# A two-layer hybrid trunk on one core: half of item 2's third down piece loaded ahead, the last gate's first unit loaded behind the experts, and the last embedding's up products moved into items 4 and 6

## The chip, the core and the metric

One core of one Trainium2 chip runs the whole forward pass in one launch. The metric is the device time of one execution in microseconds (us); the kernel before takes 1494.27 us, the median of three runs.

## The reference, cut to what matters

256 tokens of width 1024 pass two layers. Each has two token mixers, a channel mixer (dense in layer 0, two of eight experts in layer 1) and a gated embedding. All of it is float32. What the change touches is the end of layer 1:

```python
def moe_swiglu(h, w_router, wg, wu, wd):
    ...
    gates = jnp.sum(jax.nn.one_hot(top_idx, N_EXPERTS, dtype=jnp.float32) * w[..., None], axis=1)

    def expert(acc, xs):
        g_e, wg_e, wu_e, wd_e = xs
        return acc + g_e[:, None].astype(t.dtype) * swiglu(t, wg_e, wu_e, wd_e), None
...
            x = x + moe_swiglu(h2, w_router[j], w_moe_gate[j], w_moe_up[j], w_moe_down[j])

        gate_p = jax.nn.sigmoid(rms_norm(x, g_ple[i]) @ w_ple_gate[i])
        x = x + gate_p * (p[i].astype(x.dtype) @ w_ple_up[i])
```

Of the last two lines, `p[i] @ w_ple_up[i]` depends on the inputs alone and can be computed at any time; `gate_p` needs the sum over all experts.

## The kernel before, in words

**Layer 0 and the mixers** (up to about 631 us) read each weight unit of 128 x 2048 floats (1 MB) into one of six `raw` slots, split it into a high part (ScalarE, `w_hi`) and a low part (VectorE, `w_lo`), and multiply three times.

**The experts** (from about 636 to 1459 us) are run as items. An item is one expert with up to 96 tokens (a big item) or 64 tokens (a small one). Here there are eight: items 1, 3, 5 and 7 are big, items 2, 4, 6 and 8 small. In the code an item's number counted from 0 is `turn`. Every item streams the expert's three matrices once, 44 MB, as 24 pieces: eight gate pieces and eight up pieces of 128 x 3584 floats (1792 KB), then eight down pieces, alternately of 4 rows (2048 KB) and 3 rows (1536 KB) to a partition. Pieces live in `ring` and, the first of each kind, in `arena_spot`. The products take the weights as the moving operand straight from there, in float32.

**The order of loads** is the order in which SP issues them on its one queue, which all 16 DMA engines serve in turn. SP waits on `pieces_used`, which TensorE raises behind every piece, until the place that a load overwrites is free (`BEHIND`, `BEHIND_BEFORE`), and then issues it with `load_expert` (L598). Some loads of the first two items have places of their own, so that they can go out earlier: item 1's first up piece goes to `first_up` (L610), and item 2's first two down pieces to `second_down` (L629) and `second_down_more` (L630), issued when TensorE has finished item 1's first up piece. The first of the four units of the last embedding's gate weights goes to `first_end` (L611), right behind `first_up`. The other three units go to `arena_spot` behind the last item's pieces (L650): units 2 and 3 as soon as the last item's first down piece is used, unit 4 once `w_lo` of unit 2 is made.

**An item on TensorE** is `item` (L2207): gate products, up products, `flip_act` (transposes of the activations), the down products piece by piece, then for all but the last item `gather_next` (the next item's tokens) and two `spread_tile` (this item's rows added into `x`). In the last item `ple_up_half` (L2121) stands behind four of the down pieces: it multiplies `p_whole` with `up_weights` for one tile of 128 tokens and one half of the columns.

**ScalarE in the last item** does in this order: the two silus; `take_ple_up` for both tiles (L926, PSUM to `normed`); `high_of(0)`, which makes `w_hi` of the first gate unit (L992); `take_y` (L958), which scales the item's result and so starts the final sum; `high_of(1)` and `high_of(2)` (L992); then `hT_hi` of the last norm (L765), which the gate products need. VectorE makes `w_lo` (L1652) and adds the last rows into `x` (L1660).

**The tail**: the gate products run unit by unit, then a sigmoid, the product with the up result, the addition and the store for each quarter of the output.

Of the kernel before, what the change touches and what calls it, by code (L numbers as in the profile page):

```python
# [33 lines left out]
ALU = mybir.AluOpType  # L34
# [27 lines left out]
def build_trunk(nc, x_in, p_in, lb_logits, g_mix, w_in, q_norm, k_norm, sinks, hgrn_norm, w_pa, w_pb, w_o,  # L62
# [136 lines left out]
    SECOND_AHEAD = (DOWN0, DOWN0 + 1)  # L199
    BY_GROUP = (3, 2)  # L200
# [16 lines left out]
    SPREAD_COUNT = [1, 3, 2, 4]  # L217
    P_BANK = [4, 7]
# [12 lines left out]
    with ExitStack() as ctx:  # L231
# [3 lines left out]
        def sem(name):  # L235
            return ctx.enter_context(nc.semaphore(name))
# [16 lines left out]
        first_end = nc.alloc_sbuf_tensor_at("first_end", [P, UNIT], F32, offset=nc.sbuf_base - 4 * UNIT)  # L253
        innerT = [a[:, :].rearrange("p (k t) -> p k t", k=4) for a in inner]
# [26 lines left out]
        ple_up = normed  # L281
# [139 lines left out]
        second_down_filled = [sem(f"second_down{n}_filled") for n in range(2)]  # L421
# [132 lines left out]
        def _(sp):  # L554
# [56 lines left out]
            sp.dma_start(end_raw(0).rearrange("p (k n) -> p k n", n=D), PLE_UNITS[1][0]).then_inc(first_end_filled, 16)  # L611
# [18 lines left out]
            sp.dma_start(second_down_more.rearrange("p (r n) -> p r n", n=D), second[DOWN0 + 1]).then_inc(second_down_filled[1], 16)  # L630
            for n in range(DOWN0 + 1, ITEM_PIECES):
                sp.wait_ge(pieces_used, BEHIND[n] + 1)
                load_expert(n, first[n])
            for n, source in enumerate(second):
                if n not in SECOND_AHEAD:
                    sp.wait_ge(pieces_used, ITEM_PIECES + BEHIND[n] + 1 if n in BEHIND else BEHIND_BEFORE[n] + 1)
                    load_expert(n, source)
            with sp.Fori(1, later_items) as t:
                e = sp.value_load(item_expert_i[0:1, bass.ds(t + 1, 1)], min_val=0, max_val=EXPERTS - 1)
                for n, source in enumerate(chosen_pieces(e)):  # L640
# [4 lines left out]
                    load_expert(n, source)  # L645
            sp.wait_ge(pieces_used, later_items * ITEM_PIECES + (DOWN0 + 1))
# [91 lines left out]
        def _(act_e):  # L738
# [189 lines left out]
            def experts():  # L928
# [38 lines left out]
                with act_e.Fori(0, PAIRS - 1) as t:  # L967
# [4 lines left out]
                    item(SMALL, small)  # L972
                    take_y(SMALL, small)
# [20 lines left out]
                for t in range(TILES):  # L994
                    take_ple_up(t)
# [10 lines left out]
            def embedding(layer):  # L1006
# [16 lines left out]
                else:  # L1023
                    for piece, (t, half) in enumerate(PIECES):
# [4 lines left out]
                        nc.scalar.activation(ple_gate[:, t, half * BANK:(half + 1) * BANK], banks(2 * t + half), ACT.Sigmoid,  # L1029
# [58 lines left out]
        def _(dve):  # L1088
# [591 lines left out]
            def embedding(layer):  # L1680
# [10 lines left out]
                for piece, (t, half) in enumerate(PIECES):  # L1691
# [12 lines left out]
                    link(nc.vector.tensor_tensor(ple_gate[:, t, cols], ple_gate[:, t, cols], up, ALU.mult))  # L1704
                    nc.vector.tensor_tensor(x[:, t, cols], x[:, t, cols], ple_gate[:, t, cols], ALU.add).then_inc(x_updated, 1)
# [42 lines left out]
        def _(pe):  # L1748
# [372 lines left out]
            def ple_up_half(t, half):  # L2121

                p_cols = p_whole.rearrange("p (k t) -> p k t", k=PLE // P)
                if t and half == 0:
                    pe.wait_ge(ple_up_taken, t)
# [54 lines left out]
            def experts():  # L2180
# [24 lines left out]
                ple_up_behind = {1: (0, 0), 2: (0, 1), 3: (1, 0), 4: (1, 1)}  # L2205

# [170 lines left out]
```

## Time and profile before

| what | value |
|---|---|
| time, median of 3 runs | 1494.27 us (1493.28 to 1494.91) |
| span of the profiled execution, first to last instruction | 1492.4 us |
| the median's distance from that span (what lies around it, and the difference between runs) | 1.9 us |
| TensorE busy, share of the span | 1462.7 us, 98% |
| VectorE, ScalarE, GpSimd busy | 517.5, 393.3, 37.4 us |
| read from HBM | 465.70 MB, 313 GB/s over the span |
| DMA engines' share, by fortieths of the span, from the middle to the last but one | 0.9 or more each |

A busy TensorE is not a TensorE at its peak, since a product that runs and one that is limited by its neighbour look alike. For a load the queue's own rows give the time of issue and the time from issue to landing; the sum of both is when the data can be used.

### The profile page before, as it was taken

The page shows a single profiled execution, that of the slowest core. Times are in us where ns is not written, and L with a number is a line of the kernel's source. Part 1 is how long each engine was busy: PE and PEld are TensorE (multiplying, and loading weights), DVE is VectorE, ACT ScalarE, POOL GpSimd, SP SyncE. Part 2 cuts the span into 40 slices and gives each one's busy share as a digit, 9 for nine tenths or more (in the row PEclk, how much of TensorE's full clock was granted, in tenths as well). Part 3 has the DMA queues.
Part 4 walks back from the last instruction along what each step waited for, and adds up shares of the span by engine and source line. Part 5 has one row for each costly group of instructions (what it writes and reads, how often), then busy time and mean ns, then how long its engine had stood idle before and what let it go on. Part 6 is the DMA issues. An engine that isn't in the chain of part 4 may idle for free.

```text
span 1492.4 us, 26547 instructions
## 1 busy us (share of the span) xinstructions
PE 1462.7 (98%) x12030; PEld 936.4 (63%) x12030; DVE 517.5 (35%) x717; ACT 393.3 (26%) x462; POOL 37.4 (3%) x49
## 2 busy tenths in 40 slices
PE   9999999999999999999999999998999998999997
PEld 7888888888888888743654445643447533347335
DVE  7885754454457876630111101101101111010014
ACT  6576554434455665410000000000000000000014
POOL 0100000000000100020000000000000000000000
PEclk9999999999999999999999999999999999999999
DMA  9544555555455454799999999999999999999991
GB/s 343 187 139 164 168 197 192 191 182 196 170 186 188 144 162 171 290 364 426 402 414 427 426 426 421 410 427 427 426 426 421 420 428 425 426 427 406 425 418 71
DMA packets 78711, 468.57 MB, mean 314 GB/s; under 512 B 6588, under 2 KB 10316, under 8 KB 54028
## 3 DMA queue, kind: packets, MB, share of 16 engines
q1 hardware_dynamic: 77804, 465.92, 78.6%
q8 instruction: 94, 1.54, 0.4%
q0 software_dynamic: 624, 0.74, 0.2%
q10 hardware_dynamic: 176, 0.27, 0.1%
q14 instruction: 13, 0.11, 0.0%
HBM read 465.70 MB, written 1.07 MB: 313 GB/s over the span
## 4 chain that ended last, share of the span: by engine, by line
PE 88%; DMA 6%; DVE 4%; issue 1%; ACT 1%; SPq 0%; DVEq 0%; ACTq 0%
PE ps L1768 50%; PE ps L1756 11%; PE ps L1758 11%; PE ps L1757 11%; DMA ring<-in_w_moe_down 4%; DMA ring<-in_w_moe_up 1%; PE ps L1765 1%; PE ps L1763 1%; PE ps L1764 1%; PE ps L1771 1%; DMA raw<-in_w_in 1%; DVE x L1616 1%; DVE arena L1629 0%; PE ps L2094 0%; DVE w_lo L1104 0%
## 5 line engine op out<-in xcount | busy, mean ns | idle before, releaser
L1768 PE MATMUL ps<-ring,arena 128*32 128x448 f32 (+3 forms) x6260 | 636.6, 485 | 10.6 <-DMA ring<-in_w_moe_down 10.0
L1768 PEld LDWEIGHTS ps<-ring,arena 128*32 128x32 f32 (+1 forms) x6260 | 288.8, 116 | 353.5 <-issue 298.1
L1104 DVE TENSOR_TENSOR w_lo<-raw,w_hi 128x2048 fp32r<-128x2048 f32 x99 | 226.2, 2291 | 125.1 <-ACT w_hi L749 124.9
L1756 PE MATMUL ps<-w_hi,hT_hi 128*128 128x512 f32 (+1 forms) x640 | 250.1, 391 | 3.5 <-DVE hT_lo L1186 1.4
L1758 PE MATMUL ps<-w_hi,hT_lo 128*128 128x512 f32 (+1 forms) x640 | 246.0, 384 | 0.0
L1757 PE MATMUL ps<-w_lo,hT_hi 128*128 128x512 f32 (+1 forms) x640 | 245.8, 384 | 0.0
L749 ACT ACTIVATE w_hi<-raw 128x2048 fp32r<-128x2048 f32 x99 | 189.3, 1915 | 110.6 <-PE ps L1758 105.1
L1629 DVE TENSOR_TENSOR arena<-arena,ps 128x896 f32<-128x896 f32 x20 | 21.8, 1088 | 416.0 <-PE ps L1768 416.0
L1768 PE MATMUL ps<-arena 128*32 128x32 f32 (+9 forms) x2156 | 138.6, 344 | 6.3 <-DVE arena L1585 2.9
L1756 PEld LDWEIGHTS ps<-w_hi,hT_hi 128*128 128x128 f32 x640 | 120.3, 188 | 28.7 <-issue 3.2
L1758 PEld LDWEIGHTS ps<-w_hi,hT_lo 128*128 128x128 f32 x640 | 120.3, 188 | 24.3
L1757 PEld LDWEIGHTS ps<-w_lo,hT_hi 128*128 128x128 f32 x640 | 120.4, 188 | 22.4
L1768 PEld LDWEIGHTS ps<-arena 128*32 128x32 f32 (+5 forms) x2156 | 75.8, 125 | 61.8 <-issue 47.8
L1483 DVE COPY arena<-ps 128x384 f32<-128x384 f32 (+1 forms) x8 | 4.1, 508 | 243.0 <-PE ps L1768 243.0
L956 ACT ACTIVATE arena<-ps,gate_now 128x256 f32<-128x256 f32 x12 | 4.8, 472 | 300.9 <-PE ps L1768 300.9
L948 ACT ACTIVATE arena<-ps 128x896 f32<-128x896 f32 x20 | 18.4, 918 | 241.0 <-PE ps L1768 241.0
L1756 PE MATMUL ps<-w_hi,inner_hi 128*128 128x512 f32 x136 | 53.2, 391 | 0.0
L1758 PE MATMUL ps<-w_hi,inner_lo 128*128 128x512 f32 x136 | 53.0, 390 | 0.0
L1757 PE MATMUL ps<-w_lo,inner_hi 128*128 128x512 f32 x136 | 52.9, 389 | 0.0
L958 ACT ACTIVATE arena<-ps,gate_now 128x512 f32<-128x512 f32 x4 | 2.8, 688 | 171.7 <-PE ps L1768 171.7
L1768 PEld LDWEIGHTS ps<-arena,normed 128*128 128x128 f32 (+1 forms) x352 | 33.2, 177 | 5.0 <-issue 5.0
L1768 PE MATMUL ps<-arena,normed 128*128 128x96 f32 (+2 forms) x352 | 35.0, 263 | 0.0
(310 smaller groups left out, 899.2 us busy)
## 6 DMA issues: line engine op xcount, KB each, us to landing
ring<-in_w_moe_gate SPq DMA_DIRECT2D x56, 1792.0 KB, 15.8
ring<-in_w_moe_up SPq DMA_DIRECT2D x56, 1792.0 KB, 18.5
ring<-in_w_moe_down SPq DMA_DIRECT2D x24, 2048.0 KB, 22.9
ring<-in_w_moe_down SPq DMA_DIRECT2D x31, 1536.0 KB, 22.0
raw<-in_w_in SPq DMA_DIRECT2D x37, 1024.0 KB, 6.9
raw<-in_w_dense_gate SPq DMA_DIRECT2D x14, 1024.0 KB, 5.1
raw<-in_w_dense_up SPq DMA_DIRECT2D x14, 1024.0 KB, 5.1
raw<-in_w_dense_down SPq DMA_DIRECT2D x14, 1024.0 KB, 4.8
```

The lines of the kernel that those rows point to most:

```text
L749: nc.scalar.activation(w_hi[:, n % SLOTS, :], raw[:, raw_at(n), :], ACT.Copy).then_inc(high_ready, 1)
L948: nc.scalar.activation(group_act(b), group_ps(b), ACT.Silu).then_inc(silu_ready, 1)
L1104: nc.vector.tensor_tensor(w_lo[:, n % SLOTS, :], raw[:, raw_at(n), :], w_hi[:, n % SLOTS, :].bitcast(F32), ALU.subtract).then_inc(low_read ...
L1616: nc.vector.tensor_tensor(xv, xv, ps[:, 4 * t:4 * t + used, 0:D // used], ALU.add).then_inc(tile_added, 1)
L1629: nc.vector.tensor_tensor(group_act(b), group_act(b), group_ps(b), ALU.mult).then_inc(item_act_ready, 1)
L1756: nc.tensor.matmul(o, x_parts[0][x_cols], parts[0], start=first, stop=False)
L1757: nc.tensor.matmul(o, x_parts[0][x_cols], parts[1], start=False, stop=False)
L1758: return nc.tensor.matmul(o, x_parts[1][x_cols], parts[0], start=False, stop=last)
L1763: nc.tensor.matmul(o, x_parts[0][x_cols], parts[0], start=first, stop=False)
L1764: nc.tensor.matmul(o, x_parts[0][x_cols], parts[1], start=False, stop=False)
L1765: return nc.tensor.matmul(o, x_parts[1][x_cols], parts[0], start=False, stop=last)
L1768: return nc.tensor.matmul(o, lhsT, rhs, start=start, stop=stop, skip_group_check=second_in_bank)
```

## The change

Three things are moved, with the memory that they need.

1. The load of the last gate's first unit into `first_end` moves on SP's queue from behind `first_up` to behind all expert pieces. The place is the same.
2. In the memory so freed (`second_down_half`, the same addresses) the first two rows of item 2's third down piece, 1 MB, are loaded ahead, right behind `second_down_more`. In that piece's usual place in the queue only its other two rows are loaded.
3. The last embedding's up products leave item 8. Tile 0 is computed in item 4 and tile 1 in item 6, one half behind the second down piece and one behind the fourth; TensorE then waits for ScalarE's copy before it reuses those banks. The copy goes to `toks` in place of `normed` (which the later items still read), and the last gate's sigmoid to `last_gate`, the former place of `up_weights`. ScalarE's loop over the pairs of items is written out, since two of the three passes now hold one copy more.

```diff
+    SECOND_HALVED = DOWN0 + 2
+    ROWS_AHEAD = UNIT // D
...
+    PLE_UP_PAIR = (1, 2)
+    PLE_UP_BEHIND = {1: 0, 3: 1}
...
+        second_down_half = nc.alloc_sbuf_tensor_at("second_down_half", [P, UNIT], F32, offset=nc.sbuf_base - 4 * UNIT)
...
-        ple_up = normed
+        ple_up = toks[:, 0:2048].rearrange("p (t n) -> p t n", t=TILES)
+        last_gate = arena[:, 8704:8704 + UNIT].rearrange("p (t n) -> p t n", t=TILES)
...
             sp.dma_start(first_up[:, :], first[UP0]).then_inc(spot_filled[UP0 % SPOTS], 16)
-            sp.dma_start(end_raw(0).rearrange("p (k n) -> p k n", n=D), PLE_UNITS[1][0]).then_inc(first_end_filled, 16)
...
             sp.dma_start(second_down_more.rearrange("p (r n) -> p r n", n=D), second[DOWN0 + 1]).then_inc(second_down_filled[1], 16)
+            sp.dma_start(second_down_half[:, :].rearrange("p (r n) -> p r n", n=D), second[SECOND_HALVED][:, 0:ROWS_AHEAD, :]).then_inc(
+                second_down_filled[2], 16)
...
-                    load_expert(n, source)
+                    if n == SECOND_HALVED:
+                        sp.dma_start(expert_mem[n][:, ROWS_AHEAD:, :], source[:, ROWS_AHEAD:, :]).then_inc(spot_filled[n % SPOTS], 16)
+                    else:
+                        load_expert(n, source)
...
                     load_expert(n, source)
+            sp.dma_start(end_raw(0).rearrange("p (k n) -> p k n", n=D), PLE_UNITS[1][0]).then_inc(first_end_filled, 16)
             sp.wait_ge(pieces_used, later_items * ITEM_PIECES + (DOWN0 + 1))
...
-                with act_e.Fori(0, PAIRS - 1) as t:
+                for t in range(PAIRS - 1):
...
                     item(SMALL, small)
+                    if t in PLE_UP_PAIR:
+                        take_ple_up(PLE_UP_PAIR.index(t))
                     take_y(SMALL, small)
...
-                for t in range(TILES):
-                    take_ple_up(t)
                 high_of(0)
                 take_y(SMALL, final)
...
                     for u in range(1, 2 * QUARTERS):
                         wait_filled(DOWN0 + u)
                         down_products(u, range(groups)).then_inc(pieces_used, 1)
-                        if not next_rows and u in ple_up_behind:
-                            ple_up_half(*ple_up_behind[u])
+                        if up_tile is not None and u in PLE_UP_BEHIND:
+                            ple_up_half(up_tile, PLE_UP_BEHIND[u])
+                    if up_tile is not None:
+                        pe.wait_ge(ple_up_taken, up_tile + 1)
```

On SP's queue, in item 1, before the change (`first_end` is the last gate's first unit; `second_down` and the arena row of 3072 behind it are item 2's first two down pieces):

```order
L611 DMA first_end<-in_w_ple_gate 128x2x1024
L598 DMA ring<-in_w_moe_up 128x3584 x7
L598 DMA arena<-in_w_moe_down 128x4096
L626 TENSOR_LOAD n_items_i
L626 ISA x2
L627 TENSOR_LOAD item_expert_i
L627 ISA x2
L629 ISA
L629 DMA second_down<-in_w_moe_down 128x4096
L630 ISA
L630 DMA arena<-in_w_moe_down 128x3072
L598 DMA ring<-in_w_moe_down 128x3072
```

and after it:

```order
L604 DMA ring<-in_w_moe_up 128x3584 x7
L604 DMA arena<-in_w_moe_down 128x4096
L632 TENSOR_LOAD n_items_i
L632 ISA x2
L633 TENSOR_LOAD item_expert_i
L633 ISA x2
L635 ISA
L635 DMA second_down<-in_w_moe_down 128x4096
L636 ISA
L636 DMA arena<-in_w_moe_down 128x3072
L637 ISA
L637 DMA second_down_half<-in_w_moe_down 128x2048
```

The row on `first_end` has gone from its head, and one row of 2048 floats to a partition, `second_down_half`, stands new ahead of item 1's second down piece.

On the same queue, at the end of the last item, before the change:

```order
L598 ISA
L598 DMA ring<-in_w_moe_down 128x3072
L638 REGISTER_ALU
L638 COMPARE_AND_BRANCH
L646 ISA
L650 DMA arena<-in_w_ple_gate 128x2x1024 x3
L654 DMA trunk_out<-x 128x512 x4
```

and after it:

```order
L604 DMA ring<-in_w_moe_down 128x3072
L649 REGISTER_ALU
L649 COMPARE_AND_BRANCH
L657 DMA first_end<-in_w_ple_gate 128x2x1024
L658 ISA
L662 DMA arena<-in_w_ple_gate 128x2x1024 x3
L666 DMA trunk_out<-x 128x512 x4
```

The row on `first_end` now stands behind the last expert piece and ahead of the other three units.

On TensorE, in the last item's down products before the change (rows with `p_tok` are the up products; the trace has two records for each of these instructions):

```order
L2280 REGISTER_ALU
L1768 MATMUL ps<-arena 64x512 x8
L1768 MATMUL ps<-ring,arena 64x512 x6
L1768 MATMUL ps<-arena,p_tok 32x512 x8
L2218 REGISTER_ALU
L1768 MATMUL ps<-ring,arena 64x512 x8
L1768 MATMUL ps<-arena,p_tok 32x512 x8
L1768 MATMUL ps<-ring,arena 64x512 x6
L1768 MATMUL ps<-arena,p_tok 32x512 x8
L1768 MATMUL ps<-ring,arena 64x512 x8
L1768 MATMUL ps<-arena,p_tok 32x512 x8
L1768 MATMUL ps<-ring,arena 64x512 x20
```

and in item 4 after the change (the rows with `ident` are the transposes of the activations, the last two `gather_next` and `spread_tile`):

```order
L2261 MATMUL ps<-ident,arena 128x128 x14
L1781 MATMUL ps<-arena 64x512 x8
L1781 MATMUL ps<-ring,arena 64x512 x6
L1781 MATMUL ps<-arena,p_tok 32x512 x8
L1781 MATMUL ps<-ring,arena 64x512 x14
L1781 MATMUL ps<-arena,p_tok 32x512 x8
L1781 MATMUL ps<-ring,arena 64x512 x28
L1781 MATMUL ps<-arena,normed 128x96 x16
L1781 MATMUL ps<-arena 128x512 x4
```

The four rows with `p_tok` have left the last item, whose down pieces now follow each other directly; two of them stand behind the second and the fourth down piece of item 4, and item 6 has the same rows.

## Rows read from the trace of the kernel before

**Rows 1.** Chain of waits, last item to the last norm: start us, us, what

```profile
1426.41 32.30 PE ps L1768 x176
...
1459.39 3.70 ACT w_hi L992 x2
1463.09 0.76 ACT hT_hi L765 x2
```

**Rows 2.** SP's timeline: issue of the last down piece and of gate unit 3

```profile
1424.15 0.33 SPq L598 DMA_DIRECT2D ring<-in_w_moe_down  x1
...
1430.52 0.48 SPq L650 DMA_DIRECT2D arena<-in_w_ple_gate  x1
```

**Rows 3.** DMA issues, the two loads of rows 2: count, KB, us from issue to landing

```profile
ring<-in_w_moe_down SPq DMA_DIRECT2D x1, 1536.0 KB, 30.9
...
arena<-in_w_ple_gate SPq DMA_DIRECT2D x1, 1024.0 KB, 29.5
```

**Rows 4.** Groups by form, TensorE: the up products of the last embedding

```profile
L1768 PE MATMUL ps<-arena,p_tok 128*32 128x512 f32 x64 | 7.7, 598 | 0.0
```

**Rows 5.** TensorE's timeline, last item: one down piece of three rows

```profile
1439.86 2.80 PE L1768 MATMUL ps<-ring,arena 128*64 128x512 f32 x12
```

**Rows 6.** TensorE's waits, 1000 to 1042 (item 4) and 1205 to 1252 (item 6)

```profile
PE ps L1768 <- DMA ring<-in_w_moe_down: 4.2, 2, 2.1
...
PE ps L1768 <- DMA ring<-in_w_moe_down: 5.8, 3, 2.1
```

**Rows 7.** Busy time by stretch; at the row's end TensorE's clock, DMA share, GB/s

```profile
647.50:649.50 2.00, 2.00 (x28) 0.76 (x24) 1.41 (x6) 0.00 (x0) 1.81 (x3) 1.00 0.13 42
...
768.00:930.00 162.00, 160.48 (x1431) 76.61 (x1431) 16.25 (x31) 7.06 (x8) 0.00 (x0) 1.00 1.01 426
...
951.00:1455.00 504.00, 489.87 (x4460) 232.58 (x4452) 51.66 (x100) 23.38 (x32) 0.00 (x0) 0.99 1.00 423
...
1033.90:1037.30 3.40, 3.40 (x10) 0.98 (x8) 0.00 (x0) 0.00 (x0) 0.00 (x0) 0.50 0.99 419
```

**Rows 8.** SP's timeline: seven issues, items 1, 2, 4 and 5

```profile
631.52 0.44 SPq L611 DMA_DIRECT2D first_end<-in_w_ple_gate  x1
648.85 0.33 SPq L598 DMA_DIRECT2D ring<-in_w_moe_up  x1
...
720.88 0.34 SPq L598 DMA_DIRECT2D arena<-in_w_moe_gate  x1
...
761.83 0.33 SPq L598 DMA_DIRECT2D arena<-in_w_moe_up  x1
...
962.05 0.33 SPq L598 DMA_DIRECT2D arena<-in_w_moe_up  x1
...
1060.99 0.33 SPq L598 DMA_DIRECT2D ring<-in_w_moe_up  x1
...
1065.51 0.33 SPq L598 DMA_DIRECT2D ring<-in_w_moe_up  x1
```

**Rows 9.** DMA issues: the last six loads of rows 8, in that order

```profile
ring<-in_w_moe_up SPq DMA_DIRECT2D x1, 1792.0 KB, 8.4
...
arena<-in_w_moe_gate SPq DMA_DIRECT2D x1, 1792.0 KB, 12.2
...
arena<-in_w_moe_up SPq DMA_DIRECT2D x1, 1792.0 KB, 9.8
...
arena<-in_w_moe_up SPq DMA_DIRECT2D x1, 1792.0 KB, 10.3
...
ring<-in_w_moe_up SPq DMA_DIRECT2D x1, 1792.0 KB, 22.9
...
ring<-in_w_moe_up SPq DMA_DIRECT2D x1, 1792.0 KB, 24.3
```

**Rows 10.** ScalarE's timeline, last item: `high_of(0)` and `take_y`

```profile
1450.93 1.90 ACT L992 ACTIVATE w_hi<-first_end 128x2048 fp32r<-128x2048 f32 x1
...
1458.81 0.69 ACT L958 ACTIVATE arena<-ps,gate_now 128x512 f32<-128x512 f32 x1 [5.97 <-PE ps L1768]
```

More of the change, by code:

```diff
@@ L420, in build_trunk @@
         first_end_filled = sem("first_end_filled")
-        second_down_filled = [sem(f"second_down{n}_filled") for n in range(2)]
+        second_down_filled = [sem(f"second_down{n}_filled") for n in range(3)]
         up_weights_filled = sem("up_weights_filled")
@@ L1028, in embedding @@
                             act_e.wait_ge(units_used, base + GATE_UNITS)
-                        nc.scalar.activation(ple_gate[:, t, half * BANK:(half + 1) * BANK], banks(2 * t + half), ACT.Sigmoid,
+                        nc.scalar.activation(last_gate[:, t, half * BANK:(half + 1) * BANK], banks(2 * t + half), ACT.Sigmoid,
                                              scale=rstd[:, t:t + 1]).then_inc(ple_gate_ready, 1)
@@ L1703, in embedding @@
                         up = banks(4 + 2 * t + half)
-                    link(nc.vector.tensor_tensor(ple_gate[:, t, cols], ple_gate[:, t, cols], up, ALU.mult))
-                    nc.vector.tensor_tensor(x[:, t, cols], x[:, t, cols], ple_gate[:, t, cols], ALU.add).then_inc(x_updated, 1)
+                    gate = last_gate if layer else ple_gate
+                    link(nc.vector.tensor_tensor(gate[:, t, cols], gate[:, t, cols], up, ALU.mult))
+                    nc.vector.tensor_tensor(x[:, t, cols], x[:, t, cols], gate[:, t, cols], ALU.add).then_inc(x_updated, 1)
             def first_low_part(part):
@@ L2211, in item @@
                     is_first, is_second = turn == 0, turn == 1
+                    up_tile = PLE_UP_PAIR.index(turn // 2) if not big and turn < TAIL and turn // 2 in PLE_UP_PAIR else None
                     def wait_filled(piece):
@@ L2216, in wait_filled @@
                         else:
+                            if is_second and piece == SECOND_HALVED:
+                                pe.wait_ge(second_down_filled[2], 16)
                             elsewhere = 16 if turn > 1 and piece % SPOTS in [n % SPOTS for n in SECOND_AHEAD] else 0
@@ L2259, in down_products @@
                                 weights = (second_down_more if u else second_down)[:, j * D:(j + 1) * D]
+                            elif is_second and DOWN0 + u == SECOND_HALVED and j < ROWS_AHEAD:
+                                weights = second_down_half[:, j * D:(j + 1) * D]
                             else:
```

8 lines of the change are left out of this document (3 added, 5 removed).

## The prediction

> **What bounds the kernel now.** Start at the end, with the chain of waits. In the last item it lies on TensorE without a break from 1426.4 us for 32.3 us, to 1458.7, then on ScalarE's two `w_hi` copies to 1463.1 and the norm's `hT_hi` behind them [rows 1]. A reader could stop here and call the end bound by TensorE. The loads say otherwise: the last down piece was issued at 1424.15 and landed 30.9 us later, at 1455.05 [rows 2, 3]. A piece of three rows takes about 2.7 us [rows 5], so TensorE began it at 1456.0, one microsecond after it could. Next, the stretches: from 951 to 1455 the 16 DMA engines are busy throughout, at 423 GB/s [rows 7], and TensorE waits for down pieces in items 4 and 6, 4.2 and 5.8 us [rows 6]. So from item 4 on the time is set by when the queue delivers the last piece; TensorE's work has to fit beside that. I call that landing L, and ask of each part how far it moves L, or the distance from L to the end.
>
> **The up products.** The last item loses 64 matmul records, 7.7 us [rows 4], and the pieces that it then waits for land when they land. What is left is L plus one piece: TensorE ends at about L + 2.9, against L + 3.7 now. Items 4 and 6 take 3.85 us each. Item 4 waits 4.2 us now, and behind its second wait the clock stands at 0.50, its lower level of 1.2 GHz, for 3.4 us [rows 6, 7], which costs 1.7 more. Covering 3.85 of these 5.9 delays nothing, nor in item 6 with its 5.8. If that cover went, because pieces come earlier, the items would end earlier all the same. The new wait for ScalarE's copies stands before `gather_next`, with four down pieces (some 12 us) between the last up product and it; ScalarE has nothing else there. I count nothing. Of the four SP issues touched each takes 0.3 to 0.5 us [rows 2, 8], on an engine that mostly waits.
>
> **The first unit's old place.** It is issued at 631.5 [rows 8]. If its 1.05 MB delayed what follows, taking it away would give 2.5 us at 423 GB/s. But the next piece can be issued only when TensorE frees it, at 648.85 [rows 8], and from 647.5 to 649.5 the DMA engines are 0.13 busy [rows 7]: they had finished the unit and stood idle. The load was free, and its removal moves L by nothing. Bounds: 0 and 2.5; I take 0.
>
> **The half piece ahead.** It puts 2.5 us of bytes in front of the rest of item 1's down pieces and item 2's gate pieces, and takes 2.5 us out of item 2's third down piece. On a queue that is never empty this is neutral. But it is empty at times in between. From the landing of item 2's first gate piece (720.88 + 12.2 = 733.1) to that of its first up piece (761.83 + 9.8 = 771.6) eight pieces of 1.835 MB take 38.5 us [rows 8, 9]; at the 426 GB/s of the stretch behind them [rows 7] they would take 34.5. Four microseconds are lost, since SP issues there only as TensorE's down products free places. With 2.5 us more waiting in front the queue should not run dry there. Not all of the four come back: also on a full queue a step of 1.5 us turns up now and then, as between the pieces issued at 1060.99 and 1065.51, which land at 1083.9 and 1089.8, 5.9 us apart instead of 4.3 [rows 8, 9], and one such step falls in this stretch by my reading of the landings. I take 4.0 - 1.5 = 2.5; bounds 0 and 4.0. The pieces in between come at worst 2.5 us later, in items without DMA waits, and a delay of TensorE there is swallowed by item 4's waits.
>
> **Is it kept?** An earlier stream meets item 4's gate pieces, which are released by a TensorE that has not become earlier. The tightest is the first up piece of item 4, issued at 962.05, landed 10.3 us later; on an empty queue the piece issued at 648.85 took 8.4 [rows 8, 9]. So only 1.9 us of advance is sure there, and up to 0.6 may be given back. From item 5 on TensorE runs earlier too. I take L earlier by 2.3.
>
> **The tail.** The first gate unit now comes behind the last piece, so the three units land at L + 2.5, L + 5.0 and L + 7.5. Now units 2 and 3 are the only ones there, and the third is in at 1430.52 + 29.5 = 1460.0, which is L + 5.0 [rows 2, 3]. ScalarE takes them in program order: `high_of(0)` of 1.9 us [rows 10] from L + 2.5 to L + 4.4, and `take_y` behind it at L + 4.5, where it now starts at L + 3.8 (1458.81) [rows 10]; 0.6 us later `high_of(1)`, to L + 6.9; then `high_of(2)`, which must wait for its unit until L + 7.5 and ends at L + 9.3. The norm's `hT_hi` follows there, and now stands at L + 8.0 (1463.09) [rows 1]. From there on nothing changes. Cost: 1.3 us; the bounds are 0.7 (only `take_y` late) and 2.5 (all of one unit). That ScalarE copies nothing else in the last item any more gives no time, since it waits for the units.
>
> **Sum.** 2.3 earlier, 1.3 later: 1.0 us less. Against the span of 1492.4 this is 1491.4; on the median of the runs, 1.9 us above that span, 1494.27 - 1.0 = **1493.3 us**. About 0.2%, or 3.0 us, is what a measurement of this kernel can tell from no change; the forecast lies within it.
>
> **A rule against the change.** In item 4 the row shows the clock at 0.50 for 3.4 us, after TensorE had waited for two down pieces [rows 6, 7]. The last item, stripped of its up products, would wait in the same way, for its 4-row pieces. The Trainium skill's page TensorE: Matmul & The Clock Gate, section HAM oscillation, says that bursts of matmuls parted by waits for DMA start at the halved clock and lose time at each. The trace agrees for items 4 and 6. On the down pieces it costs nothing by my sum: TensorE would end 1.7 us later, near L + 4.5, when `take_y` is held by ScalarE anyway. If it falls in what follows, one more such stretch would make the sum 1495.0; that is a rival below.
>
> **Rivals.**
>
> *The tail waits and the queue gives nothing back.* Place: ScalarE's `high_of(0)` and `high_of(2)`, which stand on units that now queue behind the last piece. Price 1.3 us. It decides as soon as L moves by less than 1.3, as when item 4's shortage takes back what item 2 regained, or when the four microseconds were slow transfers rather than an empty queue. With L unmoved: 1494.27 + 1.3 = 1495.6, slower. For it: TensorE's release times there stay as they are. Against: the bytes in front of item 2's shortage are certain.
>
> *The clock falls in the tail.* The idle times of TensorE around the final sum grow by about a microsecond and follow waits of 2 us. One stretch of 3.4 us at 0.50 costs 1.7: 1493.3 + 1.7 = 1495.0. For it: item 4's row. Against: the gate products start behind work of their own, and in the tail now the clock stays up.
>
> *The first unit was not free.* Then 2.5 us come on top: 1490.8; with all four microseconds regained 1489.3. Against: the 0.13.
>
> *TensorE sets the end.* Then all 7.7 us go: 1486.6. For it: the unbroken chain in the last item. Against: the landing at 1455.05, one microsecond before its use.
>
> That the change doesn't do what it says is excluded for the order, which its rows show.
>
> **How the numbers follow.** Forecast 0.55, tail without regain 0.15, clock 0.13, first unit not free 0.13, TensorE 0.04. Faster by over 0.2%: 0.03 of the first (the full four microseconds), 0.09 of the fourth, all of the last, 0.16. Slower by over 0.2%: 0.02, 0.04 and 0.03 of the first three, where clock and lost regain meet, 0.09. Within: 0.75. The range goes from 1490.6, which takes in half of the first unit's case, to 1495.8, which takes in the tail without regain and the clock; the forecast's own range is 1492.0 to 1494.8.
>
> **What would show it.** Right: DMA still idle at 648 us; item 2's gate pieces landing at 4.3 us distance, without the lost four; the last down piece 2.3 us earlier against the span's start; TensorE in the last item waiting about 2 us for each piece of four rows; ScalarE's `take_y` directly behind `high_of(0)`, and `high_of(2)` begun when its unit lands. Wrong: a last piece that lands at 1455 as now (the regain failed), or by 1452 (more than the shortage came back); TensorE's last piece still beginning well behind its landing; a clock of 0.50 among the gate products; any wait of TensorE in item 2 or for ScalarE's copies in items 4 and 6.

## The result, and the profile after

The change makes the kernel slower by a little: 1496.65 us (median of 17 runs, 1494.74 to 1498.08) against 1493.95 for the kernel before on the same chip (17 runs, 1491.92 to 1494.99), a ratio of 1.0019 with the 95% interval [1.0013, 1.0025]. The forecast was 1493.3, its range ended at 1495.8. The profiled execution has a span of 1495.9, where before had 1492.4: 3.5 us to explain, in an execution a little longer than the median.

The chain of waits of the change, last item (start us, us, what):

```profile
1427.21 3.67 PE ps L1781 x16
...
1431.32 31.97 DMA arena<-in_w_ple_gate
1463.31 1.92 ACT w_hi L1006
```

Against [rows 1], TensorE's block of 32.3 us has gone from the chain. In its place stands a load: the last of the three units that now queue behind the experts, and behind it ScalarE's copy of that unit. SP's timeline and the DMA issues give the landings that matter:

```profile
1424.95 0.33 SPq L604 DMA_DIRECT2D ring<-in_w_moe_down  x1
1425.49 1.44 SPq L657 DMA_DIRECT2D first_end<-in_w_ple_gate  x1
```

```profile
ring<-in_w_moe_down SPq DMA_DIRECT2D x1, 1536.0 KB, 30.9
...
first_end<-in_w_ple_gate SPq DMA_DIRECT2D x1, 1024.0 KB, 32.8
```

The last down piece is there at 1424.95 + 30.9 = 1455.85, the first unit at 1458.3, and by the chain the third at 1431.32 + 31.97 = 1463.3: L, L + 2.5 and L + 7.5. L, the landing of the last down piece, is 0.8 later than the 1455.05 of [rows 2, 3], where it was to be 2.3 earlier.

From there, ScalarE's timeline:

```profile
1458.41 1.91 ACT L1006 ACTIVATE w_hi<-first_end 128x2048 fp32r<-128x2048 f32 x1 [58.89 <-DMA first_end<-in_w_ple_gate]
1460.22 0.68 ACT L970 ACTIVATE arena<-ps,gate_now 128x512 f32<-128x512 f32 x1
1460.89 1.91 ACT L1006 ACTIVATE w_hi<-arena 128x2048 fp32r<-128x2048 f32 x1
1463.31 1.92 ACT L1006 ACTIVATE w_hi<-arena 128x2048 fp32r<-128x2048 f32 x1 [0.50 <-DMA arena<-in_w_ple_gate]
1465.13 1.54 ACT L777 ACTIVATE hT_hi<-ps,params 128x256 fp32r<-128x256 f32 x4
```

`hT_hi` begins at L + 9.3, where it stood at L + 8.0 [rows 1]: the tail's 1.3 us. VectorE has a part in it that the prediction did not name. Its low part of the first unit used to be made during the down products; now it stands ahead of the sums of x:

```profile
1460.44 2.29 DVE L1664 TENSOR_TENSOR w_lo<-first_end,w_hi 128x2048 fp32r<-128x2048 f32 x1 [32.07 <-ACT w_hi L1006]
1462.65 1.88 DVE L1672 TENSOR_TENSOR x<-x,ps 128x512 f32<-128x512 f32 x3
```

Then TensorE, first its timeline and then two stretches of the windows (busy time and instructions of each engine, granted clock, DMA share, GB/s):

```profile
1463.98 1.09 PE L1784 MATMUL ps<-ident,x 128*128 128x128 f32 x8 [1.04 <-DVE x L1672]
1466.91 0.79 PE L1769 MATMUL ps<-w_hi,hT_hi 128*128 128x512 f32 x1 [1.83 <-DVE hT_lo L1198]
1467.50 0.63 PE L1770 MATMUL ps<-w_lo,hT_hi 128*128 128x512 f32 x1
1467.93 0.63 PE L1771 MATMUL ps<-w_hi,hT_lo 128*128 128x512 f32 x1
```

```profile
1452.98:1456.38 3.40, 3.40 (x10) 0.96 (x8) 0.00 (x0) 0.00 (x0) 0.00 (x0) 0.50 0.97 387
1466.60:1470.00 3.40, 3.09 (x7) 2.48 (x8) 3.40 (x5) 2.27 (x5) 0.22 (x1) 0.50 0.00 0
```

The clock falls to 1.2 GHz twice in the last item: once on the down pieces, where it hides behind the units' landings, and once where the gate products begin, which then come 0.43 apart and not 0.23. Before's profile has two such stretches as well, but in items 4 and 6 (0.50 from 1033.9 to 1037.3, 0.51 from 1242.1 to 1245.5), where TensorE waits for pieces anyway; with the up products there the change has 1.00 in both places (1020 to 1045, 1225 to 1255). From the first gate product to the end the change takes 1495.9 - 1466.9 = 29.0 us; the kernel before, with the clock up, took 27.6. So the 3.5 us between these two executions are 0.8 (L), 1.3 (from L to the first gate product) and 1.4 (the gate products). The 0.8 is less than L varies between executions, as the experiments show.

And L? The windows of the two stretches in which the queue may run short, first before, then the change:

```profile
720.00:735.00 15.00, 15.00 (x284) 10.97 (x280) 0.00 (x0) 0.00 (x0) 0.00 (x0) 1.00 0.97 390
735.00:750.00 15.00, 15.00 (x285) 10.92 (x280) 0.00 (x0) 0.00 (x0) 0.00 (x0) 1.00 0.99 403
930.00:975.00 45.00, 44.86 (x579) 29.34 (x573) 4.55 (x12) 1.59 (x4) 0.00 (x0) 1.00 0.99 408
```

```profile
720.00:735.00 15.00, 15.00 (x287) 10.94 (x280) 0.00 (x0) 0.00 (x0) 0.00 (x0) 1.00 1.01 424
735.00:750.00 15.00, 15.00 (x284) 10.96 (x280) 0.00 (x0) 0.00 (x0) 0.00 (x0) 1.00 1.01 423
930.00:975.00 45.00, 44.86 (x582) 29.48 (x576) 4.55 (x12) 1.59 (x4) 0.00 (x0) 1.00 0.98 392
```

Item 2's stretch is filled, as forecast: (424 - 390) x 15 + (423 - 403) x 15 is 0.81 MB, 1.9 us at 425 GB/s. Item 4's stretch loses (408 - 392) x 45 = 0.72 MB, 1.7 us. What was won at 720 was given back at 930.

### The profile page after: what moved, and what is told of

It is laid out like the page before. It is cut to its first block, busy times and chain, and to the rows that moved or that the text cites. A ratio compares the mean times of both kernels' runs of the same rounds, so it can differ in the third digit from the quotient of the medians.

```text
span 1495.9 us, 26517 instructions
## 1 busy us (share of the span) xinstructions
PE 1462.7 (98%) x12030; PEld 936.2 (63%) x12030; DVE 517.4 (35%) x717; ACT 390.5 (26%) x460; POOL 37.5 (3%) x49
## 4 chain that ended last, share of the span: by engine, by line
PE 85%; DMA 10%; DVE 4%; issue 1%; ACT 1%; SPq 0%; DVEq 0%; ACTq 0%
PE ps L1781 46%; PE ps L1769 11%; PE ps L1771 11%; PE ps L1770 11%; DMA ring<-in_w_moe_down 4%; DMA ring<-in_w_moe_up 3%; DMA arena<-in_w_ple_gate 2%; PE ps L1778 1%; PE ps L1776 1%; PE ps L1777 1%; PE ps L1784 1%; DMA raw<-in_w_in 1%; DVE x L1628 1%; DVE arena L1641 0%; PE ps L2107 0%
## 5 line engine op out<-in xcount | busy, mean ns | idle before, releaser
L1769 PEld LDWEIGHTS ps<-w_hi,hT_hi 128*128 128x128 f32 x640 | 120.7, 189 | 29.1 <-issue 3.2
L820 ACT ACTIVATE arena<-ps,rstd 128x512 f32<-128x512 f32 (+1 forms) x40 | 24.4, 662 | 36.3 <-PE ps L1771 36.3
```

The costliest lines, as they stand in the source:

```text
L820: nc.scalar.activation(dst(t), src, func, scale=rstd[:, t:t + 1]).then_inc(proj_taken, 1)
L1769: nc.tensor.matmul(o, x_parts[0][x_cols], parts[0], start=first, stop=False)
```

## The experiments

All times are medians of 11 runs, for the change and the kernel before of 17; each ratio is to runs of the kernel before on the same chip. "L to gate" goes from the landing of the last down piece to the first gate product, "gate to end" from there to the end of the span; both are of the one profiled execution, as is L.

| kernel | time | ratio | L | L to gate | gate to end |
|---|---|---|---|---|---|
| before | 1493.95 | 1 | 1455.0 | 9.8 | 27.6 |
| the change | 1496.65 | 1.0019 [1.0013, 1.0025] | 1455.8 | 11.1 | 29.0 |
| `e1_ups_alone` | 1493.36 | 1.0000 [0.9991, 1.0009] | 1453.3 | 10.4 | 27.6 |
| `e2_loads_alone` | 1496.26 | 1.0016 [1.0006, 1.0025] | 1453.7 | 11.1 | 30.3 |
| `e3_no_half` | 1496.29 | 1.0020 [1.0011, 1.0029] | 1453.7 | 12.7 | 29.1 |
| `e4_filler` | 1495.69 | 1.0014 [1.0005, 1.0023] | 1454.2 | 11.1 | 28.9 |
| `e5_item4_half` | 1494.79 | 1.0002 [0.9993, 1.0011] | 1452.7 | 12.1 | 29.0 |
| `e6_unit_mid` | 1494.01 | 0.9998 [0.9989, 1.0007] | 1453.8 | 9.8 | 29.0 |
| `e10_tail_order` | 1497.55 | 1.0022 [1.0013, 1.0031] | 1452.3 | 13.1 | 30.3 |
| `e11_tail_awake` | 1494.57 | 1.0005 [0.9996, 1.0014] | 1454.5 | 11.1 | 27.6 |
| `e13_half4_tail_awake` | 1492.44 | 0.9995 [0.9986, 1.0004] | 1452.4 | 11.5 | 27.6 |
| `e14_half4_awake_high` | 1491.72 | 0.9983 [0.9974, 0.9992] | 1453.6 | 10.7 | 27.6 |
| `e16_before_awake` | 1492.86 | 0.9994 [0.9985, 1.0003] | 1453.8 | 9.9 | 27.5 |

L of one execution is no measure of a gain of 1 us: the three kernels with the loads of before have 1455.0, 1453.3 and 1453.8, the five with the change's loads lie between 1452.3 and 1455.8. The next table takes a part of that out. It gives the landings against before's profile, counted from TensorE's end of item 1's first piece. Before is the latest of its group: the other kernels with its loads have the last piece 1.3 ahead of it, so the rows are to be compared with these too.

| loads | kernels | item 3's first piece | item 4's first up piece | last down piece |
|---|---|---|---|---|
| as before | `e1`, `e16` | 0.1, -0.2 | -1.8, -1.3 | -1.3, -1.3 |
| first unit late, no half piece | `e3` | 0.4 | -1.5 | -1.3 |
| of the change | change, `e2`, `e4`, `e10`, `e11` | -2.4, -2.7, -2.3, -2.6, -2.5 | 0.3, -1.0, -0.7, -1.2, -1.0 | 0.5, -1.0, -0.6, -2.3, 0.4 |
| first unit between the two places | `e6` | -0.2 | -0.8 | -1.2 |
| half of item 4's piece ahead too | `e5`, `e13`, `e14` | -1.6, -2.1, -2.0 | -0.5, -1.1, 0.1 | -2.6, -2.3, -2.5 |

**One part at a time.** `e1_ups_alone` keeps the loads of before and moves only the up products:

```diff
-    SECOND_HALVED = DOWN0 + 2
+    SECOND_HALVED = None
...
             sp.dma_start(first_up[:, :], first[UP0]).then_inc(spot_filled[UP0 % SPOTS], 16)
+            sp.dma_start(end_raw(0).rearrange("p (k n) -> p k n", n=D), PLE_UNITS[1][0]).then_inc(first_end_filled, 16)
...
-            sp.dma_start(second_down_half[:, :].rearrange("p (r n) -> p r n", n=D), second[SECOND_HALVED][:, 0:ROWS_AHEAD, :]).then_inc(
-                second_down_filled[2], 16)
...
-            sp.dma_start(end_raw(0).rearrange("p (k n) -> p k n", n=D), PLE_UNITS[1][0]).then_inc(first_end_filled, 16)
```

> Only the up products are moved (to items 4 and 6); the last gate's first unit is loaded early as before, no half piece ahead. Theory (the last item without its up products lets TensorE idle between pieces, and the halved clock that follows reaches the gate products): the last down piece lands as before, the clock row shows 0.50 twice from the last item on, time 0.9 to 1.7 us above before. Rival (the clock falls because the units behind the experts make the tail wait longer): with the units early again the gate products run at full clock, and since TensorE ends the last item 0.8 us sooner the time is about 0.8 us below before.

The ratio is 1.0000 and the gate products run at the full clock, as the rival said; its gain of 0.8 does not show. On the last down pieces the clock fell, TensorE ended them at L + 4.3 (before: L + 3.7), and the gate products begin 0.6 later behind L. By the time, the up products may stand in items 4 and 6 or in the last: a cost or a gain of more than 0.09% lies outside the interval.

`e2_loads_alone` moves only the loads; the up products stand in the last item:

```diff
-                        if up_tile is not None and u in PLE_UP_BEHIND:
-                            ple_up_half(up_tile, PLE_UP_BEHIND[u])
+                        if not next_rows and 1 <= u <= 4:
+                            if u == 3:
+                                pe.wait_ge(ple_up_taken, 1)
+                            ple_up_half((u - 1) // 2, (u - 1) % 2)
```

> Only the loads are changed (first unit behind the experts, half piece ahead); the up products stand in the last item as before. Theory: the last down piece lands within 0.5 us of before, the tail pays 1.3 us for the units, the clock stays at 1.00 to the end of the gate products; time 1.3 to 1.8 us above before, and about 1.7 below the changed kernel. Rival (late units make the clock fall): a stretch at 0.50 in the gate products all the same, time 3 us above before, as the changed kernel.

1.0016, and 30.3 us from the first gate product to the end: the loss lies in the loads, and the clock falls in the gate products though the last item has its up products. The theory missed on the clock; the rival had it.

`e3_no_half` is the change without the half piece:

```diff
-    SECOND_HALVED = DOWN0 + 2
+    SECOND_HALVED = None
...
-            sp.dma_start(second_down_half[:, :].rearrange("p (r n) -> p r n", n=D), second[SECOND_HALVED][:, 0:ROWS_AHEAD, :]).then_inc(
-                second_down_filled[2], 16)
```

> The changed kernel without the half piece ahead: item 2's third down piece is loaded whole in its usual place, the first unit still comes behind the experts. Theory (what the half piece gains in item 2 is lost again at item 4's gate and first up pieces, where the queue runs dry): the last down piece lands within 0.5 us of where the changed kernel has it, the time is within 0.5 us of the changed kernel. Rival (the gain is kept, and some other effect hides it): the last piece lands 2.4 us later than in the changed kernel, and the time is 2 us above it.

1.0020 against the change's 1.0019: the half piece changes nothing that shows. The second table shows why: without it item 3's first piece is not early, and yet the last piece lands as early as in the kernels that have it. Nor does the last piece land earlier than in `e1` and `e16`, which load the first unit in its old place (-1.3 in all three), so that place was free.

`e4_filler` is the change with four up products computed a second time in the last item, into banks that nobody reads:

```diff
+                        if not next_rows and 1 <= u <= 4:
+                            ple_up_half((u - 1) // 2, (u - 1) % 2, False)
```

> The changed kernel, with the four up products computed once more behind four down pieces of the last item; nothing reads the repeats. Theory (the missing up products let the clock fall): the clock row is 1.00 in the last item and in the gate products, time 1.7 us below the changed kernel. Rival (the tail's longer waits make it fall): the stretch at 0.50 in the gate products stays, time as the changed kernel.

1.0014, and in the profiled execution the clock falls in the gate products as in the change, 28.9 us from there to the end: the work beside the down pieces did not keep the clock in the tail. The median lies 1.0 below the change's, but the intervals overlap.

**Where the advance goes.** `e5_item4_half` uses the same half piece again for item 4:

```diff
+                    if halved and n == GATE0 + 1:
+                        sp.wait_ge(pieces_used, ITEM_PIECES + SECOND_HALVED + 1)
+                        sp.dma_start(second_down_half[:, :].rearrange("p (r n) -> p r n", n=D),
+                                     sources[SECOND_HALVED][:, 0:ROWS_AHEAD, :]).then_inc(second_down_filled[2], 16)
...
+            load_item(1, False)
+            load_item(2, True)
+            with sp.Fori(3, later_items) as t:
+                load_item(t, False)
```

> This is the change with the same half piece used twice: the first half of item 4's third down piece also goes to the free memory, issued ahead of item 4's second gate piece, once item 2 has read that memory. My theory now: the landings of the change were 2.4 us early from item 2's down pieces on and lost all of it at item 4's first up piece, whose issue TensorE fixes, because SP's queue had run empty ahead of it (6.6 us between two landings instead of 4.3). With 7.3 KB a partition more in the queue there, item 4's up pieces follow without that gap: the last down piece lands 2.0 to 2.7 us earlier than in the change, and the time is 1494.0 to 1494.8 where the change has 1496.65. Rival (the advance is lost to something that a load more in the queue doesn't fill): the up pieces and the last down piece land as in the change, within 0.7, and the time is 1496 to 1497.5.

The time is 1494.79 and the ratio 1.0002, at the top of what the theory gave; its interval ends below where the change's begins. L lies 3.1 us ahead of the change's in the two profiles. (The half piece is 8 KB to a partition, not the 7.3 of the expectation.) Its windows at items 2 and 4:

```profile
720.00:735.00 15.00, 15.00 (x286) 10.98 (x280) 0.00 (x0) 0.00 (x0) 0.00 (x0) 1.00 1.01 426
...
930.00:975.00 45.00, 44.86 (x582) 29.52 (x576) 4.55 (x12) 1.59 (x4) 0.00 (x0) 1.00 1.00 414
```

The second stretch moves 414 GB/s, with the first one still full; the five kernels with the change's loads move 392 to 401 there, those with before's loads 408 to 413. In all three kernels with this second half piece the last down piece lands 2.3 to 2.6 ahead of before's profile, and so 1.0 to 1.3 ahead of `e1`, `e16` and `e3`. So the stretch at 930 is a place where the change loses its advance; how much of the 2.5 us of the median is L, single profiles can't say. One detail of the expectation missed: the up pieces do not come early there, since the extra megabyte stands in front of them; the gain shows when the third down piece is half as long.

**What the tail costs.** `e6_unit_mid` has the up products in the last item and loads the first unit between its two places:

```diff
+            sp.wait_ge(pieces_used, ITEM_PIECES + SECOND_HALVED + 1)
+            sp.dma_start(end_raw(0).rearrange("p (k n) -> p k n", n=D), PLE_UNITS[1][0]).then_inc(first_end_filled, 16)
             with sp.Fori(1, later_items) as t:
...
-            sp.dma_start(end_raw(0).rearrange("p (k n) -> p k n", n=D), PLE_UNITS[1][0]).then_inc(first_end_filled, 16)
```

> This is the change with the up products back in the last item and the last gate's first unit loaded ahead of item 3's pieces, into the same memory, once TensorE has read the half piece there: between the two places that the unit had. Theory (the half piece brings the queue 2.4 us forward, a unit takes 2.5 us of it, and a tail whose first unit is long there keeps the clock): the last down piece lands within 1 us of before's, the tail is as before's (span less landing 37.3 to 38.0), no fall of the clock in the gate products, and the time is 1493.0 to 1494.3, before's. Rival (the half piece or the wait for it costs something by itself): 1495 or more, with the last landing 1.5 us or more late.

0.9998, and 9.8 us from L to the gate products, as before: with the unit there in time the tail's 1.3 us are gone, so it is the place behind the experts that costs them. On the clock the expectation missed. TensorE's timeline and the window at its gate products:

```profile
1461.06 1.09 PE L1785 MATMUL ps<-ident,x 128*128 128x128 f32 x8 [0.77 <-DVE x L1673]
1463.56 0.79 PE L1770 MATMUL ps<-w_hi,hT_hi 128*128 128x512 f32 x1 [1.40 <-DVE hT_lo L1199]
```

```profile
1463.50:1466.90 3.40, 3.35 (x8) 2.67 (x9) 3.40 (x4) 2.19 (x4) 0.48 (x1) 0.52 0.00 0
```

The waits of 0.77 and 1.40 are before's own, and the clock fell in this execution all the same. Late units are thus no condition for it; they may make it more frequent: without products in the waits it fell in the gate products in the profiles of all six kernels with late units, and in one of the three with the unit early (before, `e1`, `e6`). Two kernels with products in the waits show what the clock is worth. Both have

```diff
                 pe.wait_ge(spread_ready, tail + (TAIL + 1))
+                stay_awake(TRB, 3)
                 pe.wait_ge(y_ready, tail + (TAIL + 2))
...
+                stay_awake(TRB, 4)
                 flip_summed_x(0)
+                stay_awake(TRB, 7)
```

`e11_tail_awake` on the change:

> This is the change with 14 products of ones by ones put on TensorE, into a bank that nothing holds then, in the three waits between the last down piece and the gate products; nothing is left out. Theory (the gate products' half clock costs 1.7 us and comes from TensorE's waits in the tail): granted clock 1.0 in the first gate products, 0.23 us apart instead of 0.43, and 1494.7 to 1495.3. Rival (the clock's fall is set by something else, or what it costs is hidden behind the weights' low parts on VectorE): the gate products begin and end as in the change, 1496.2 to 1497.

`e16_before_awake` on the kernel before:

> The kernel before with the same 14 products of ones in TensorE's waits of the tail. Theory (the products help by the clock alone, and before had the full clock in the tail already): as before, within 0.5 us. Rival (the products help in another way too, or the clock falls in the tail of before in many executions): faster by 1 us or more. If the products delay the tail by themselves: slower by 0.5 to 1.5.

On the change they bring 0.14%, 2.1 us (1.0019 to 1.0005). TensorE's timeline and the window that answer to the rows of the change above:

```profile
1465.63 0.50 PE L1769 MATMUL ps<-w_hi,hT_hi 128*128 128x512 f32 x1 [0.27 <-DVE hT_lo L1198]
1465.97 0.40 PE L1770 MATMUL ps<-w_lo,hT_hi 128*128 128x512 f32 x1
1466.20 0.39 PE L1771 MATMUL ps<-w_hi,hT_lo 128*128 128x512 f32 x1
```

```profile
1465.60:1469.00 3.40, 3.37 (x19) 2.90 (x20) 3.40 (x4) 2.74 (x6) 0.51 (x1) 1.00 0.00 0
```

Clock 1.00, 0.23 us from product to product, 27.6 us to the end, and still 11.1 us from L to the gate: the clock has been taken out and the tail's waits are left. On before the median falls too, by 0.9, between theory and rival, though the interval [0.9985, 1.0003] takes in no change. The mean clocks of single executions point the same way: of 92 of the kernel before, the 33 with 0.998 or more took 1492.67 (median), the 27 with 0.996 or less 1494.75; of the change's 17, the 6 with 0.997 or more took 1495.5, the 11 others 1496.8. A mean clock counts every fall, wherever it lies: before's profile has 0.997 with its two in items 4 and 6, that of `e6` has 0.996 with the same two and a third in the gate products. That before loses its clock in the tail in a part of its executions fits this, but no profile of it shows it. With the products in both kernels the difference is 1.0005 against 0.9994, some 1.6 us: 1.3 of waits, and the rest within what L scatters. The other 1.2 of the change's 2.8 us go, by this difference, to the clock. The intervals leave each of these shares open by a microsecond or more.

`e10_tail_order` alters the order of the tail instead:

```diff
                 if n == 5:
                     high(range(0, 4))
+                    late_high[0](2)
...
                 high_of(1)
-                high_of(2)
+                late_high.append(high_of)
...
-                low_of(0)
-
                 def add_last(piece):
...
                 add_last(2)
+                low_of(0)
                 norm_low(5, PLE_GAIN + KD, range(0, 2))
```

> This is the change with two places altered in the tail: VectorE forms the low part of the last gate's first unit behind the first three sums of x and not ahead of them, and ScalarE forms the high part of the third unit behind the first four high parts of hT. Theory (the tail's waits follow from VectorE's 2.29 us low part ahead of the sums and ScalarE's 1.92 us high part ahead of hT, and with shorter waits the clock falls less): the gate products begin 8.3 to 9.0 us behind the last down piece instead of 11.1, and either all of them at the full clock (time 1493.5 to 1494.2) or the first ones still at the half (1495.0 to 1495.6). Rival (the landings of the units set the tail): begin as in the change, within 0.4, time 1496 to 1497.

It came out no better than the change (1.0022), which neither account had. In its profile L is early, TensorE has done the down products before the units are there and waits 2.32 us for `take_y`, and the clock falls twice from there on:

```profile
1457.46 3.56 PE L1783 MATMUL ps<-arena 64*128 64x512 f32 x8 [2.32 <-ACT arena L973]
1461.78 1.09 PE L1786 MATMUL ps<-ident,x 128*128 128x128 f32 x8 [0.77 <-DVE x L1673]
1465.37 0.79 PE L1771 MATMUL ps<-w_hi,hT_hi 128*128 128x512 f32 x1 [2.49 <-DVE hT_lo L1201]
```

The final sum takes 3.56 us and not 1.99, and the low part of the first unit, now behind the sums, holds up `hT_lo`: TensorE's wait for it grows from 1.83 to 2.49. What an order is worth can't be read while the clock moves.

**The parts together.** `e13_half4_tail_awake` has the edits of `e5`, `e10` and `e11`:

> The three edits together: half of item 4's third down piece ahead too, the two places of the tail's order, and the 14 products in TensorE's waits. If the three theories hold and add up, the last down piece lands 2.0 to 2.7 us earlier than in the change, the gate products begin 8.3 to 9.0 us behind it at the full clock, and the time is 1490.5 to 1492, below both kernels. If the landing doesn't move, 1493 to 1494.2; if neither moves, as the change.

1492.44, half a microsecond above the range for all three; the median is below both kernels, the interval takes in 1. The landing came early and the clock stayed up in the gate products as expected, but these began 11.5 us behind L: the new order missed. `e14_half4_awake_high` has the same without VectorE's part of it:

> The kernel of the three edits together with VectorE's order put back (the first unit's low part ahead of the sums): half of item 4's third down piece ahead, the third unit's high part behind hT's first four on ScalarE, and the 14 products. With the last down piece landing 2.5 us ahead of the change's, VectorE is free for the low part before the first sum, so that it delays the sums by 0.5 and no longer stands 1.5 us ahead of hT's low parts: the gate products begin 0.5 to 1.3 us sooner behind the end of the down products than in the three edits together, and the time is 1491.0 to 1492.2. Rival (the order on VectorE makes no difference, or the sums' delay costs as much): 1492.3 to 1493.5.

1491.72, ratio 0.9983 [0.9974, 0.9992]: the one version whose interval lies below before, by 2.0 us in the medians on the same chip. Against before with the same 14 products (`e16`, 1492.86) the intervals overlap. Its TensorE and its window, of an execution that was the longest of the eleven:

```profile
1458.76 1.99 PE L1798 MATMUL ps<-arena 64*128 64x512 f32 x8 [1.49 <-ACT arena L987]
1460.68 1.16 PE L1798 MATMUL ps<-ones 128*128 128x128 f32 x8
1461.80 1.09 PE L1801 MATMUL ps<-ident,x 128*128 128x128 f32 x8
1462.72 1.73 PE L1798 MATMUL ps<-ones 128*128 128x128 f32 x14
1464.29 0.50 PE L1786 MATMUL ps<-w_hi,hT_hi 128*128 128x512 f32 x1
```

```profile
1464.20:1467.60 3.40, 3.40 (x21) 2.87 (x20) 3.40 (x5) 3.40 (x4) 0.00 (x0) 1.00 0.00 0
```

The products of ones shorten the waits, and the gate products follow at the full clock. The time lies in the expected range. Of the reason given for it, the measure was badly chosen: from TensorE's end of the down products to the gate products it took 7.9 us here and 7.2 in `e13`, because `e14`'s TensorE was done 2.8 us behind L where `e13`'s, with the clock down on its last pieces, needed 4.3. In both the final sum begins at L + 5.2, when ScalarE's `take_y` lets it. From there to the gate products `e14` took 5.5 us and `e13` 6.3, and `e13`'s chain runs through the low part that its VectorE makes behind the sums:

```profile
1457.54 2.04 PE ps L1797 x8
...
1460.84 1.91 DVE w_lo L1681
...
1463.88 0.50 PE ps L1785
```

So in these two profiles the low part ahead of the sums is 0.8 us better, within the 0.5 to 1.3 expected. The times alone don't show it, as the intervals of the two overlap.

## Why the prediction was wrong, step by step

**What bounds the kernel**: right. With half of item 4's piece ahead the landing came earlier (2.3 to 2.6 us ahead of before's profile, 1.0 to 1.3 ahead of the others with its loads), and the ratio fell from the change's by 0.17% (2.5 us); moving the 7.7 us of up products alone gave 1.0000.

**The up products**: right. TensorE ended its down products at L + 4.3, not L + 2.9, because the clock fell there; that is the case in which the text foresaw L + 4.5, and it stayed hidden: in `e11`, done at L + 2.8, the final sum begins at L + 5.2 as in the change. The chances against "TensorE sets the end" were sound.

**The first unit's old place**: right; the load was free, and its removal gave nothing (`e3`).

**The half piece ahead**: right, and well sized. 2.5 us were forecast to come back, 2.3 to 2.7 are there at item 3's first piece in the five kernels with the change's loads.

**Is it kept?** This is the first step that failed. It let up to 0.6 us be given back and took L as 2.3 earlier; as far as the landings tell, all of it was. At the last piece the five kernels with the change's loads lie between 0.5 behind and 2.3 ahead of before's profile (mean 0.6 ahead), those with before's loads or without the half piece between 0 and 1.3 ahead (mean 1.0). By the times, `e3` and the change differ by 0.0001 of before's, some 0.1 us, and their intervals leave room for about 1.6, not for 2.3. The error is in the row that it took. It priced the slack at item 4 by one load, 10.3 us against 8.4 on an empty queue, which says how long that piece waits and not how much the queue delivers around it. The window in [rows 7] that was to show a full queue began at 951; from 930 to 975 the kernel before moved 408 GB/s, not 426, so the queue was short there already. SP issues there when TensorE frees places, and TensorE had not become earlier: item 4's first up piece was issued at 962.05 [rows 8], and in the change at 962.33, with 0.28 between the two kernels' starts. Bytes that arrive earlier ahead of a fixed release then only make the queue run dry sooner (392 GB/s).

**The tail**: right in size, 1.3 us (`e2` and the change against before, and gone in `e6`), and in its path, from `take_y` at L + 4.4 over the third unit's landing at L + 7.5 to `hT_hi` at L + 9.3. What it left out is VectorE's low part ahead of the sums, which stands close behind: in `e14`, where ScalarE no longer waits for the third unit ahead of `hT_hi`, the gate products begin only 0.4 sooner, at L + 10.7.

**The rule against the change, and the clock.** This is the second step that failed, by its chance. In the change the clock stood at 0.50 for 3.4 us in the gate products, which cost 1.4 in the profiled execution and, by the difference of ratios above, about 1.2 in the median. The Trainium skill, TensorE: Matmul & The Clock Gate, section HAM oscillation, describes bursts of products that begin at the halved clock after each wait for DMA, with the engine losing time at each. The rows of the change agree in part: on the down pieces the clock is at 0.50 behind one of the two waits of 2.10 us for a piece and at 1.00 behind the other (1443.5 to 1450.0), and in the tail it falls among waits of 0.87 to 1.83 us for other engines. The text set that aside since "in the tail now the clock stays up". This was true of one profiled execution of before; in `e6`, with the same waits, it was not.

**The rivals.** Two of them came true together, the tail's waits without the regain (1495.6 on the median shown) and the clock (1.7 more): 1497.3, where 1.0019 gives 1494.27 x 1.0019 = 1497.1. That these agree so well is partly luck, as the clock cost some 1.2 in the median and not 1.7. The two were given 0.28 in all, but as separate cases; where they meet, a part of the 0.09 for slower, lay outside the range. They may well not be independent, since late units lengthen the very waits behind which the clock falls; the profiles (six of six against one of three) point that way and don't prove it.

## What to carry to other kernels

A transfer that is brought forward keeps its lead only up to the next stretch in which loads are issued as a busy engine frees places; look at the GB/s of each such stretch, from before its first issue, and fill the last of them too (filling it alone was not tried). A load moved out of a free place to behind the last needed byte costs the waits of everyone who takes it in program order, and a change that lengthens an engine's waits at the end has to be priced with the lower clock behind them. A clock seen in one profiled execution is one draw: the mean clocks of the other runs hint how often it is otherwise, though they count falls anywhere, and a few products of ones in TensorE's waits (14 here; 2.1 us on the change, on before no more than the noise) kept the gate products at 1.00 in all four profiles that have them.

## What the runs showed beyond that

The last landing scatters: the same loads put it at 1455.0, 1453.3 and 1453.8, and the change's loads between 1452.3 and 1455.8, so one profile cannot measure a gain of one microsecond in L. The units behind it scatter as well, and the tail with them. In `e3` and `e5` 12.7 and 12.1 us passed between L and the gate products, where the change has 11.1. In both the chain runs, as in the change, through the third unit's load, first `e3`, then `e5`:

```profile
1429.21 33.57 DMA arena<-in_w_ple_gate
...
1462.80 1.91 ACT w_hi L1004
```

```profile
1428.12 33.09 DMA arena<-in_w_ple_gate
...
1461.23 1.91 ACT w_hi L1020
```

That unit landed at L + 9.0 and L + 8.5 there, and at L + 7.5 in the change; the gate products begin 3.6 us behind it in all three, as in `e2`, `e4` and `e11`. TensorE's wait for `take_y` is also longer in `e3` and `e5` (2.3 us against 0.87) and their final sums run at half the clock, but that is off the chain. So a tail that hangs on loads behind the last piece takes over their scatter too, and a long tail in one profile need not come from the edit.
